# Two of four row spreads moved before the router's picks, and twelve refills split into quarters

## The edit

The rows of the first two parts are spread right after the logits' products, before TensorE's wait for the picks; the last two stay in the first step. The parts use the banks in the other order. The refills of halves 8 to 19 are issued as quarters of 1 MB: after the first unit that uses a pair of slots, the first half of each of the two slots, and after the second unit the rest. The overflow path, which does not run on this input, has semaphores of its own.

```diff
--- before
+++ after
@@ block.sync: the refills
+    SPLIT_FILLS = range(SLOTS, 20)
+        loaded_again = [sem(f"expert_half_loaded_again{i}") for i in range(SLOTS)]
+        def arrivals(m):
+            return 16 * sum(2 if i in SPLIT_FILLS else 1 for i in range(m % SLOTS, m + 1, SLOTS))
-            def unit_used(it, j):
+            def unit_used(it, j, r=1):
-                if j < STEP_UNITS - 2:
-                    sp.wait_ge(experts_done, (STEP_UNITS - 1) * it + j // 2 * 2 + 2)
+                if j < STEP_UNITS - 2 or r == 0:
+                    sp.wait_ge(experts_done, (STEP_UNITS - 1) * it + j // 2 * 2 + r + 1)
                 else:
                     sp.wait_ge(y_ready, NC * it + NC)
...
-            for m in range(SLOTS, N_HALVES - 2):
+            for first in range(SLOTS, SPLIT_FILLS.stop, 2):
+                for r in range(2):
+                    unit_used((first - SLOTS) // STEP_UNITS, (first - SLOTS) % STEP_UNITS, r)
+                    at = slice(r * D, (r + 1) * D)
+                    for m in range(first, first + 2):
+                        sp.dma_start(slots[m % SLOTS][:, at],
+                                     half_matrix(m % STEP_UNITS, m // STEP_UNITS)[:, at]).then_inc(
+                                         loaded[m % SLOTS], 16)
+            for m in range(SPLIT_FILLS.stop, N_HALVES - 2):
                 unit_used((m - SLOTS) // STEP_UNITS, (m - SLOTS) % STEP_UNITS)
                 load_expert_unit(m, m % STEP_UNITS, m // STEP_UNITS)
@@ block.tensor: the spreads
             def spread_rows(c):
-                b = 4 + 2 * (c % 2)
+                b = 6 - 2 * (c % 2)
                 if c == 0:
                     pe.wait_ge(rows_scaled, 1)
+                elif c == 1:
                     pe.wait_ge(logits_fixed, 1)
-                elif c >= 2:
+                else:
                     pe.wait_ge(x1_ready, c - 1)
...
             logits_rest()
+            spread_rows(0)
+            spread_rows(1)
             pe.wait_ge(picks_ready, 1)
...
                 if j % 2 == 0:
                     for n in pair:
-                        pe.wait_ge(loaded[n % SLOTS], 16 * fills * i2 + 16 * (n // SLOTS + 1))
+                        if again:
+                            pe.wait_ge(loaded_again[n % SLOTS], 16 * fills * (i2 - PAIRS // TWO) + 16 * (n // SLOTS + 1))
+                        else:
+                            pe.wait_ge(loaded[n % SLOTS], arrivals(TWO * STEP_UNITS * i2 + n))
...
-                    if first and 3 <= j < 3 + NC:
-                        spread_rows(j - 3)
+                    if first and 3 <= j < 5:
+                        spread_rows(j - 1)
```

More of the change, by code:

```diff
@@ L317, in half_matrix, with load_again @@
                 return (w1, w3, w2)[part // 2][0, 2 * pair + i].rearrange("(h p r) d -> h p (r d)", h=2, p=P)[part % 2]
-            def unit_used(it, j):
-                if j < STEP_UNITS - 2:
-                    sp.wait_ge(experts_done, (STEP_UNITS - 1) * it + j // 2 * 2 + 2)
+            def load_again(n, j, pair):
+                sp.dma_start(slots[n % SLOTS], half_matrix(j, pair)).then_inc(loaded_again[n % SLOTS], 16)
+            def unit_used(it, j, r=1):
+                if j < STEP_UNITS - 2 or r == 0:
+                    sp.wait_ge(experts_done, (STEP_UNITS - 1) * it + j // 2 * 2 + r + 1)
                 else:
@@ L361, in _ @@
                             unit_used(PAIRS * b + TWO * i2 + (s - 1), j)
-                            load_expert_unit(n, n % STEP_UNITS, TWO * i2 + n // STEP_UNITS)
+                            load_again(n, n % STEP_UNITS, TWO * i2 + n // STEP_UNITS)
                 sp.wait_ge(y_ready, NC * PAIRS * BLOCKS)
@@ L636, in gather, with arrived @@
                 mm.then_inc(gather_ready, 1)
-            def arrived(i2, s, j):
+            def arrived(i2, s, j, again):
                 fills = TWO * STEP_UNITS // SLOTS
@@ L680, in slot_gates, with step @@
                 mm.then_inc(slot_gates_ready, 1)
-            def step(i2, s, behind, ahead, first=False, last=False):
+            def step(i2, s, behind, ahead, first=False, last=False, again=False):
                 it = TWO * i2 + s
@@ L687, in step @@
                         pe.wait_ge(gather_drained, 4 * it + j + 1)
-                    w = [half.rearrange("p (k f) -> p k f", f=CW) for half in arrived(i2, s, j)]
+                    w = [half.rearrange("p (k f) -> p k f", f=CW) for half in arrived(i2, s, j, again)]
                     for k in range(UNIT):
@@ L726, in step @@
                 for f in range(FT):
-                    w = [half.rearrange("p (r c d) -> p r c d", r=2, c=NC) for half in arrived(i2, s, 2 * UNITS + f)]
+                    w = [half.rearrange("p (r c d) -> p r c d", r=2, c=NC) for half in arrived(i2, s, 2 * UNITS + f, again)]
                     if last and f == FT - 1:
@@ L760, in _ @@
                         pe.wait_ge(gt_drained, TWO * i2 + s)
-                        step(i2, s, False, True)
+                        step(i2, s, False, True, again=True)
                         for c in range(NC):
```

## What the kernel has to compute

```python
def hybrid_layer(x, ...):                       # 256 tokens x 2048, float32
    h = layer_norm(x, ln_in_g, ln_in_b)
    mix = hybrid_mixer(h, ...)                  # projections of 2048x5120 and 2048x2048
    h = layer_norm(ALPHA * h + mix, ln1_g, ln1_b)
    s = sigmoid(h @ w_router)                   # 32 experts in 8 groups of 4
    # the best group, in it the best two experts e, gates = s[e] / sum(s[e])
    for e in the two experts:
        ffn += gate[e] * ((silu(h @ w1[e]) * (h @ w3[e])) @ w2[e])   # 2048x512, 2048x512, 512x2048
    return layer_norm(ALPHA * h + ffn, ln2_g, ln2_b)
```

## Where the time went without the edit

| what | value |
|---|---|
| median of three | 1335.5 us (1335.18 to 1337.85) |
| profiled execution | 1336.75 us, span 1335.0 us |
| TensorE busy | 1250.1 us, 94% |
| HBM read | 469.14 MB |
| chain that ended last | PE 71%, DMA 24% |

### Its profile

One profiled execution on the slowest core, in us unless ns is written; L12 is line 12 of the kernel. 1 busy time (PEld: TensorE's weight loads), 2 busy tenths in 40 slices (PEclk: granted clock), 3 DMA queues, 4 the chain that ended last, 5 costly groups with the idle time before them and its releaser, 6 DMA issues.

```text
span 1335.0 us, 15688 instructions
## 1 busy us (share of the span) xinstructions
PE 1250.1 (94%) x6894; PEld 720.7 (54%) x6894; DVE 435.6 (33%) x620; ACT 314.0 (24%) x526; POOL 16.9 (1%) x20
## 2 busy tenths in 40 slices
PE   3999999999899999999999999999999999999993
PEld 3989999988753444444444443434444444444331
DVE  5878895755423202112020211102020111102016
ACT  4444333443421112111121111111211111122101
POOL 2000000000000000000000000000000000000001
PEclk8999999999989999999999999999999999999997
DMA  7465455555989999999999999999999999999991
GB/s 271 158 213 189 160 188 175 173 189 189 364 361 370 431 428 426 428 427 428 427 428 426 429 428 426 429 427 427 428 427 428 428 427 428 429 426 429 428 391 68
DMA packets 62920, 472.29 MB, mean 354 GB/s; under 512 B 7058, under 2 KB 7634, under 8 KB 37250
## 3 DMA queue, kind: packets, MB, share of 16 engines
q1 hardware_dynamic: 59568, 469.83, 86.3%
q10 hardware_dynamic: 3282, 1.43, 0.4%
HBM read 469.14 MB, written 2.10 MB: 353 GB/s over the span
## 4 chain that ended last, share of the span: by engine, by line
PE 71%; DMA 24%; DVE 3%; issue 1%; ACT 1%; SPq 0%; ACTq 0%; DVEq 0%
PE psum L693 29%; PE psum L467 16%; DMA ring<-in_w_dram 13%; DMA area_g<-in_w_dram 11%; PE psum L494 8%; PE psum L633 6%; PE psum L732 5%; PE psum L656 2%; PE psum L657 2%; DMA area_a<-in_x_dram 1%; PE psum L678 1%; PE psum L612 1%; DVE area_b L1529 0%; DVE area_b L1525 0%; DVE area_d L1091 0%
## 5 line engine op out<-in xcount | busy, mean ns | idle before, releaser
L693 PE MATMUL psum<-ring,area_c 128*64 128x512 f32 x1536 | 350.3, 604 | 13.8 <-DMA ring<-in_w_dram 13.8
L693 PEld LDWEIGHTS psum<-ring,area_c 128*64 128x64 f32 x1536 | 107.9, 138 | 220.6 <-issue 218.6
L1452 DVE TENSOR_TENSOR area_a<-area_a,psum 128x512 f32<-128x512 f32 x64 | 43.9, 686 | 430.7 <-PE psum L657 413.4
L732 PE MATMUL psum<-ring,area_d 128*64 128x512 f32 x768 | 168.3, 593 | 3.8 <-ACT area_d L1000 3.7
L467 PE MATMUL psum<-in_high,w_high 128*128 128x256 f32 x576 | 164.4, 285 | 3.0 <-DVE in_low L1084 3.0
L964 ACT ACTIVATE area_c<-psum,gain 128x128 f32<-128x128 f32 x256 | 96.3, 460 | 300.7 <-PE psum L633 300.7
L467 PE MATMUL psum<-in_low,w_high 128*128 128x256 f32 x576 | 163.7, 284 | 0.0
L467 PE MATMUL psum<-in_high,w_low 128*128 128x256 f32 x576 | 163.6, 284 | 0.0
L1099 DVE TENSOR_TENSOR w_low<-ring,w_high 128x2048 fp32r<-128x2048 f32 x56 | 128.3, 2291 | 79.8 <-ACT w_high L811 79.8
L811 ACT ACTIVATE w_high<-ring 128x2048 fp32r<-128x2048 f32 x56 | 107.1, 1915 | 164.2 <-PE psum L467 97.1
L693 PE MATMUL psum<-slot,area_c 128*64 128x512 f32 x256 | 116.4, 603 | 11.6 <-DMA area_g<-in_w_dram 11.6
(11 more groups left out here) (179 smaller groups left out, 988.6 us busy)
## 6 DMA issues: line engine op xcount, KB each, us to landing
ring<-in_w_dram SPq DMA_DIRECT2D x142, 2048.0 KB, 25.9
slot<-in_w_dram SPq DMA_DIRECT2D x24, 2048.0 KB, 24.1
area_g<-in_w_dram SPq DMA_DIRECT2D x24, 2048.0 KB, 28.6
ring<-in_w_in_dram SPq DMA_DIRECT2D x40, 1024.0 KB, 5.0
ring<-in_w_out_dram SPq DMA_DIRECT2D x16, 1024.0 KB, 5.1
ring<-in_w_dram SPq DMA_DIRECT2D x4, 1024.0 KB, 23.2
area_a<-in_x_dram SPq DMA_DIRECT2D x2, 1024.0 KB, 7.7
out_dram<-area_b SPq DMA_DIRECT2D x4, 512.0 KB, 2.6
```

The lines of the kernel that those rows point to most:

```text
L693: mm = pe.matmul(psum[i * CAP:(i + 1) * CAP, j // UNITS, :], gathered[:, kk, i * CAP:(i + 1) * CAP], w[i][:, r, :], start=kk == 0, stop=kk ...
L732: mm = pe.matmul(psum[i * CAP:(i + 1) * CAP, 4 + c, :], hidden_t[:, f, i * CAP:(i + 1) * CAP], w[i][:, f % 2, c, :], start=f == 0, stop=f ...
L1452: v.tensor_tensor(area_a[:, 0, cols], area_a[:, 0, cols], psum[:, at, :], ALU.add)
```

## On the chip

Change in run time: -0.28%.

| | before | after |
|---|---|---|
| median of six | 1335.58 us | 1331.74 us (1329.41 to 1334.73) |
| profiled execution | 1336.75 us, span 1335.0 us | 1331.56 us, span 1329.8 us |
| last step begins at (TensorE) | 1249.02 us | 1243.73 us |

The ratio is 0.9972, 95% interval 0.9961 to 0.9982: 3.8 us faster, 2.4 to 5.2 by the interval. A second set of eleven executions gave 0.9972 again (0.9962 to 0.9982). The ratios rest on all executions of both kernels and not on the two medians alone.

A forecast was written before the change was run, and what follows sets the result against it. Transfers, short of free slots over 376 to 436 us, were taken to bound the end: 1335.5 - 9.7 us of deficit, plus about 0.7 us of small gaps, gives 1326.5 us, range 1323.5 to 1331.5.

The forecast's parts named there:

- the sum: Whole kernel: 1335.5 - 9.7, plus about 0.7 us of small gaps, giving 1326.5 us.
- about 0.7 us of small gaps: DMA queue after the change: about 0.7 us stays lost where a quarter is asked for just too late.
- the 9.7 us: DMA queue over 376 to 436 us: deficit from lacking free slots, 60 x (1 - 359/428), never made up before.
- way to a slower kernel: Twelve split refills at 359 GB/s: 11.3 us more against 9.7 us saved, ending at about 1337 us; slower 0.05.
- The walk through the slots: Pairs of slots after the first units: each quarter is free before the queue needs it, DMA nearly without a gap.
- The clock: Gather after the wait for the picks: 6.73 us against 3.82 later; if spreads keep TensorE busy, some 2.9 us returns.
- a side case: Gather after the wait for the picks: if the clock stays low there, about 2 us of the gain are lost.
- two sides of the same 9.7 us: Refills from 376 us: quarters asked for some 3.5 us earlier; TensorE ahead, about 3.9 us of spreads leaving the first step.

## Looking back

### Why the prediction was right in kind and wrong in size

The measured time is 1331.74 us, 3.8 us below before; 1326.5 us, with a range up to 1331.5, had been forecast.

**The limit was named rightly.** The forecast said that over 376 to 436 us the transfers lack free slots (359 GB/s against 428 later) and that from then on they set the end. The second profile of the kernel before has 360 GB/s there. After the change TensorE still waits some 24 us in all for the transfers, and its last step begins at 1243.7 and 1244.8 us in two profiles where it began at 1249.0 and 1248.5.

**Two steps of the sum failed.** The first is the term for what stays of the deficit, "about 0.7 us of small gaps". It measured 2.2 us in one profile of the changed kernel (419 GB/s over 376 to 436 us, then 415 over 436 to 466) and 3.9 us in the other (408, then 412), each against 428. That is 1.5 to 3.2 us of the 5.2 us by which the forecast missed. The second is that what is saved of the 9.7 us comes off the end one for one, with no term for what is lost on the way: with 7.5 and 5.8 us in hand at 466 us, the last step began 5.3 and 4.2 us sooner than at 1249.02 us, and the median is 3.8 us lower.

The runs show three things in the first term.

1. *Quarters move at 421 GB/s, halves at 427 to 428.* Twelve refills are 25.2 MB: 59.8 us instead of 58.8, 1.0 us lost where the queue is never empty. With all refills split, the queue moved 421 GB/s over 700 us and the kernel took 1343.4 us, 7.6 us more than before. The forecast had this only as its way to a slower kernel, with a rate of 359 GB/s; the smaller real price belonged in the sum. Whether the size of the packets or the number of transfers makes it was not separated. The Trainium skill (DMA: Bandwidth & Descriptors, Why small descriptors are slow) puts a fixed cost of about three cycles on each packet beside one cycle for 32 bytes. Worked out from its figures, an estimate, 8 KB packets would be 0.6% slower than 16 KB ones; the trace has the same direction and 1.5%.
2. *The walk through the slots stopped too early.* The weights come in halves of 2 MB, and the change splits the refills of halves 8 to 19. The forecast walked through the pairs of slots to see that each of these quarters is asked for in time, and has no term for the whole halves behind them. In the changed kernel half 24 is asked for at 459 us, and the rate is 363 GB/s over 460 to 466 us, 0.9 us lost. With the split carried on to half 31 that stretch has 423 GB/s, and the kernel took 1333.3 us (ratio 0.9976, against 0.9972): the gap is gone and no time is won. Twelve more split refills cost 1.0 us by the sum above, which would balance it; the interval, 1.3 us to either side, is too wide to show that.
3. *The clock did not come back.* The spreads fill TensorE's wait for the router's picks (4.28 us idle before, 0.24 us after), but the granted clock falls to its lower level, 1.2 GHz (0.50 over 370 to 373 us), anyway, so the gather of the tokens behind it took 5.41 and 6.53 us, not 3.82. The forecast had the price of this, 2 us, as a side case, and it was the case that came. The first products of the steps start at 375.2 and 376.2 us, where they started at 375.6 and 375.0 before, and the first two refills are asked for at 378.9 and 382.3 us in one profile and 379.9 and 383.4 in the other; by the forecast the units they wait for would end at about 376 and 380. In the second profile this is the largest part: 395 GB/s over 376 to 406 us, 2.3 us lost.

**Each part alone wins little.** The forecast treated them as two sides of the same 9.7 us. With the spreads alone moved the rate rises from 359 to 391 GB/s, 60 x 32/428 = 4.5 us worth of transfers, and the kernel took 1335.3 us (ratio 0.9994, 0.9984 to 1.0003). With the quarters alone it is 386 GB/s, 3.8 us, and 1335.2 us (0.9996, 0.9987 to 1.0006). Together 419 and 408 GB/s, 8.4 and 6.9 us, and 0.9972. In the rates the two parts about add up. In the times they give less than the whole change, but the intervals (up to 2.1 and 1.7 us alone, 2.4 to 5.2 together) leave open that they add up there too. In all of these profiles less than the transfers gained early reaches the last step.

**What is lost on the way, seen but not isolated.** Up to the last step two things in the traces account for the size of the loss, and no run tells them apart from chance. First, the expert loads began later: the first part of the first one landed at 345.8 and 345.3 us in the two profiles after, at 344.9 and 344.6 before, and at 346.3 and 345.3 with the spreads and with the quarters alone. The first 192 products of the mixer, long before the change acts, took 25.87 and 25.36 us in the two profiles after and 24.81 in those before. Second, a refill is complete only when the slowest of its sixteen parts has landed. For half 181, the one that the last step waits for, the first and the last part land 6.5 and 6.4 us apart in the two profiles before and 8.2 and 8.3 us after; with the spreads alone it is 7.7, with the quarters alone 8.1. The mean rate counts all sixteen, the wait ends with the last. The Trainium skill (DMA: Bandwidth & Descriptors, Why a DMA increments its semaphore by 16 and not by 1) says that the engines of one transfer finish independently and that only the full 16 means landed; the landings here agree. Why the last part falls behind stays open; an idle gap early on is not what decides it, as with every refill split, where the early gaps are mostly gone too, it is 6.7 us.

**The last step adds a scatter of its own**, almost as large as the gain. These are the profiles, in us:

| kernel | last step begins | from there to TensorE's last product | span |
|---|---|---|---|
| before | 1249.0 | 63.2 | 1335.0 |
| before, second profile | 1248.5 | 62.5 | 1333.8 |
| spreads alone | 1247.1 | 63.3 | 1333.2 |
| quarters alone | 1247.4 | 61.6 | 1331.9 |
| the change | 1243.7 | 63.2 | 1329.8 |
| the change, second profile | 1244.8 | 65.0 | 1332.6 |

The third column is the same work in every row, and the granted clock makes most of its differences: it falls not at all in the rows of 61.6 and 62.5 us (the second has a wait for a transfer of 0.8 us more), once in those of 63.2 and 63.3, and twice in that of 65.0. The 32 products with which the step begins took 7.09 us after waits of 1.0 and 1.2 us, at a clock of 1.00, and 8.7 to 8.8 us after waits of 2.7 to 4.1 us, as the clock fell (0.81 over them in the second profile of the change). Not every such wait brings the fall: with every refill split they took 7.09 us after one of 2.8 us. The second fall in the second profile of the change is over the 64 products near the end, which take 15.65 us instead of 13.95. Such a fall costs some 1.6 to 1.7 us, and in the last step no later wait for a transfer is there to absorb it. So a single span can't show whether a change of 4 us has come: the second profile of the change ends only 1.2 us before the second profile of the kernel before, although its last step began 3.7 us sooner.

**Main cause of the measured outcome:** the queue's lack of free slots at 376 to 436 us is taken away, 359 to 419 GB/s, which is worth 8.4 us of transfers there; some 1 us of it is given back by the dip behind the split refills, and of the rest 4 to 5 us arrive at the last step. In the second profile the first number is 408 GB/s, 6.9 us. The median is 3.8 us lower.

### What to carry to other kernels

Where a stream of transfers sets the end, a stretch in which it is starved is worth its missing bytes, and only until the next place where a slot comes late: follow the walk past the last transfer that was changed. Split a transfer only where the queue would run dry, because the pieces are slower all the time (421 against 428 GB/s here), so that twelve split refills together with the moved spreads win 3.8 us, and with all of them split the kernel is 7.6 us slower than before. Take the bytes that a mean rate wins as an upper bound: a wait ends with the slowest of the parts. And where a gain is as small as one fall of the clock in the last step (1.7 us here), compare many executions and the start of the last step, not two spans.

### What the runs showed of the hardware that was not expected

- Quarters of 1 MB are in 8 KB packets and halves of 2 MB in 16 KB ones, and with the queue full the first move 294.72 MB in 700 us, the second 299.23.
- Eight products with 8 rows (8x512) keep TensorE busy for 4.1 us, and its granted clock falls as they end, as it did when it idled there (0.70 over 364 to 370 us, against 0.56). Over the five profiles with the spreads ahead of the picks these eight took 4.10, 4.44, 4.58, 4.78 and 6.16 us, so the fall reaches into them at a varying point.
- The sixteen parts of one transfer drift apart over the steps: 1.2 to 1.4 us between the first and the last at the first half, 6.4 to 8.3 us at half 181 (first and second profile of both kernels).
